# Stick-breaking attention by sigmoids and a scan of products, with transposed weights copied by two engines

### What is the reference?

```python
def stick_breaking_attention(q, k, v):
    """q, k, v: (B, L, H, Dh). A[t,s] = beta_ts * prod_{s<j<t}(1 - beta_tj), s < t."""
    ...
    for i in range(seq // Q_BLOCK):
        ...
        z = jnp.einsum('bqhd,bkhd->bhqk', q[:, q0:kv_len], k[:, :kv_len]).astype(jnp.float32) * scale
        ...
        causal = k_pos < q_pos
        log_beta = jax.nn.log_sigmoid(z)
        log_1m = jnp.where(causal, log_beta - z, 0.0)
        later = lax.cumsum(log_1m, axis=3, reverse=True) - log_1m
        w = jnp.where(causal, jnp.exp(log_beta + later), 0.0)
        outs.append(jnp.einsum('bhqk,bkhd->bqhd', w.astype(v.dtype), v[:, :kv_len]))
```

### Which lines change?

Scores are now computed with queries on the partitions and keys along the rows, one block of 128 queries of a head pair at a time (block n = 4p + i has 128(i+1) keys; 32 blocks in all). ScalarE takes two sigmoids of a block, of z into `beta` and of -z in place in PSUM. VectorE scans the latter from the last key to the first, a running product (one scan for each head). GpSimd multiplies `beta` by the product shifted by one key. TensorE transposes the weights, 128 by 128 at a time, into bank 4 (first head) and bank 5 (second head); ScalarE copies the first, VectorE the second into `ww`, and the values product reads them there. The triangle of sums, the softplus and the splits are gone.

```diff
+TURN_BANK, SPREAD_BANK = 4, 6
+def score_bank(n):
+    return 2 - n % 2 * 2
+def keys(n):
+    return P * (n % 4 + 1)
+def left_done(n):
+    return n + 1 + max(0, n - 3)
+def turned_done(n):
+    return 2 * n + 5 if n < 29 else n + 33
+def scores(K, n):
+    b = score_bank(n)
+    return K.psum[:, b:b + 2, 0:keys(n)]
+def beta(K, n):
+    return K.beta[n % 3].rearrange("p (e c) -> p e c", e=2)[:, :, 0:keys(n)]
...
+def scores_pe(K, pe, n):
+    p, i = n // 4, n % 4
     pe.wait_ge("kq", 8 + p + 1)
-    pe.wait_ge("mk", 5)
-    i = 3 * p + part
-    for ii in (i,) if part == 0 else (i, i + 1):
-        for b in part_banks(ii):
-            take(pe, b, ("wg", weighed(ii)))
-    if part == 0:
-        for j in (1, 3):
-            for e in range(2):
-                _, o, n = BLOCK[j]
-                pe.e.matmul(part_psum(K, i)[:, e, o:o + n], K.kT[heads[e], p, j * P:(j + 1) * P],
-                            K.qT[heads[e], p, j * P:T], start=(j == 1), stop=False, skip_group_check=True)
-        for e in range(2):
-            diag = part_psum(K, i)[:, e, :].rearrange("p (a c) -> p a c", c=P)[:, 0:4:3, :]
-            mm = pe.e.matmul(diag, K.idb[:, :], K.mkb[:, :].unsqueeze(1).broadcast_to([P, 2, P]), start=False,
-                             stop=False, skip_group_check=True)
-        mm.then_inc(K.S["sc"], 1)
-        return
-    for j, e in ((2, 0), (0, 1), (0, 0), (2, 1)):
-        ii = i if j == 2 else i + 1
-        n = BLOCK[j][2]
-        if (j, e) == (2, 1):
-            pe.wait_ge("pe", pe.n)
-        mm = pe.e.matmul(part_psum(K, ii)[:, e, 0:n], K.kT[heads[e], p, j * P:(j + 1) * P], K.qT[heads[e], p, j * P:T],
-                         start=(j == 0 or e == 0), stop=False, skip_group_check=True)
-        if (j, e) == (2, 0):
-            mm.then_inc(K.S["pe"], pe.up())
-    pe.e.matmul(part_psum(K, i)[:, :, 0:P], K.idb[:, :], K.mkb[:, :].unsqueeze(1).broadcast_to([P, 2, P]), start=False,
-                stop=False, skip_group_check=True).then_inc(K.S["sc"], 1)
+    pe.wait_ge("mk", 4)
     for e in range(2):
-        mm = pe.e.matmul(part_psum(K, i + 1)[:, e, 0:P], K.idb[:, :], K.mkb[:, :], start=False, stop=False,
+        take(pe, score_bank(n) + e, ("rem", left_done(n)))
+    for e in range(2):
+        r = slice(64 * e, 64 * e + 64)
+        pe.e.matmul(scores(K, n)[:, e, :], K.qT[r, p, i * P:(i + 1) * P], K.kT[r, p, 0:keys(n)], start=True, stop=False,
+                    skip_group_check=True)
+    for e in range(2):
+        mm = pe.e.matmul(scores(K, n)[:, e, i * P:(i + 1) * P], K.mkb[:, :], K.idb[:, :], start=False, stop=True,
                          skip_group_check=True)
     mm.then_inc(K.S["sc"], 1)
...
+def sigmoid_act(K, act, n):
+    z = scores(K, n)
+    act.wait_ge("sc", n + 1)
+    act.wait_ge("trn", n - 2)
+    act.other("sigmoid")
+    act.e.activation(beta(K, n), z, ACT.Sigmoid).then_inc(K.S["act"], act.up())
+    act.e.activation(z, z, ACT.Sigmoid, scale=-1.0).then_inc(K.S["sgm"], 1)
+def remain_dve(K, dve, n):
+    z, out = scores(K, n), K.left[n % 2]
+    dve.wait_ge("sgm", n + 1)
+    dve.wait_ge("wgt", n - 1)
+    dve.wait_ge("mk", 4)
     for e in range(2):
-        for n in range(2):
-            pe.e.matmul(z[:, e, 128:512], ones, B[n][:, e, 0:384], start=False, stop=False, skip_group_check=True)
-            pe.e.matmul(z[:, e, 256:512], ones, C[n][:, e, :], start=False, stop=False, skip_group_check=True)
-            pe.e.matmul(z[:, e, 384:512], ones, B[n][:, e, 384:512], start=False, stop=False, skip_group_check=True)
+        mm = dve.e.tensor_tensor_scan(out[:, e, 0:keys(n)][:, ::-1], z[:, e, :][:, ::-1],
+                                      K.zero[:, 0:1].broadcast_to([P, keys(n)]), 1.0, ALU.mult, ALU.add)
+    mm.then_inc(K.S["rem"], 1)
+def weigh_pool(K, pool, n):
+    k = keys(n)
+    w = beta(K, n)[:, :, 0:k - 1]
+    pool.wait_ge("rem", left_done(n))
+    pool.e.tensor_tensor(w, w, K.left[n % 2][:, :, 1:k], ALU.mult).then_inc(K.S["wgt"], 1)
+def turn1_pe(K, pe, n):
+    take(pe, TURN_BANK, ("wg", n + 1))
+    take(pe, TURN_BANK + 1, ("rem", turned_done(n)))
+    pe.wait_ge("wgt", n + 1)
     for e in range(2):
-        pe.e.matmul(z[:, e, :], own, A[0][:, e, :], start=False, stop=False, skip_group_check=True)
-    pe.wait_ge("spl", i + 3)
-    for e in range(2):
-        mm = pe.e.matmul(z[:, e, :], own, A[1][:, e, :], start=False, stop=True, skip_group_check=True)
-    mm.then_inc(K.S["sums"], 1)
+        for j in range(n % 4 + 1):
+            c = slice(j * P, (j + 1) * P)
+            mm = pe.e.transpose(K.bank[TURN_BANK + e][:, c], beta(K, n)[:, e, c], K.con("ident"))
+    mm.then_inc(K.S["trn"], 1)
+def turned_act(K, act, n):
+    p, i = n // 4, n % 4
+    act.wait_ge("trn", n + 1)
+    act.wait_ge("mix", p - 1)
+    act.wait_ge("hbc", 16)
+    act.e.activation(K.ww[:, p % 2, 0, i:4 * i + 1:3, :],
+                     K.bank[TURN_BANK][:, 0:keys(n)].rearrange("p (j c) -> p j c", c=P),
+                     ACT.Copy).then_inc(K.S["wg"], 1)
+def turned_dve(K, dve, n):
+    p, i = n // 4, n % 4
+    dve.wait_ge("trn", n + 1)
+    dve.wait_ge("mix", p - 1)
+    dve.wait_ge("hbc", 16)
+    dve.e.tensor_copy(K.ww[:, p % 2, 1, i:4 * i + 1:3, :],
+                      K.bank[TURN_BANK + 1][:, 0:keys(n)].rearrange("p (j c) -> p j c", c=P)).then_inc(K.S["rem"], 1)
 def mix_pe(K, pe, p):
     take(pe, 7, ("xl", 8 * 5 + p + 1))
-    pe.wait_ge("wg", 3 * p + 3)
+    pe.wait_ge("wg", 4 * p + 4)
+    pe.wait_ge("rem", turned_done(4 * p + 3))
     pe.wait_ge("vt", 8)
-    for j in (0, 1, 3, 2):
-        part, o, n = BLOCK[j]
+    for j in range(4):
         for e in range(2):
-            w = part_of(K.ww, part)[:, e, o:o + n]
+            w = K.ww[:, p % 2, e, 4 * j:3 * j + 4, :].rearrange("p i c -> p (i c)")
             v = K.Vt["w_kv"][:, j, (2 * p + e) * 64:(2 * p + e + 1) * 64]
-            mm = pe.e.matmul(K.bank[7][64 * e:64 * e + 64, j * P:T], v, w, start=(j == 0), stop=(j == 2),
+            mm = pe.e.matmul(K.bank[7][64 * e:64 * e + 64, j * P:T], v, w, start=(j == 0), stop=(j == 3),
                              skip_group_check=True)
     mm.then_inc(K.S["mix"], 1)
...
-LATE_HEADS = {2: ((0, 0), (1, 1)), 3: ((2, 5), (3, 6))}
+LATE_HEADS = {7: 0, 9: 1, 11: 2, 13: 3}
 def att1_pe(K, pe):
@@ -1373,32 +1312,35 @@
     product_pair(K, pe, "b_w_q", (0, 1), (4, 5), x, (("hcp", 9), ("hcp", 10)))
     for n in range(10, 16):
         product(K, pe, "b_w_q", n - 8, 4 + n % 4, x, ("hcp", n + 1),
-                between=(2, lambda K, pe: scores_pe(K, pe, 0, 0)) if n == 14 else None)
+                between=(2, lambda K, pe: scores_pe(K, pe, 0)) if n == 14 else None)
         if n == 12:
             head_sums_pe(K, pe, 2, 3)
         if n == 13:
             for j in range(4):
                 head_spread_pe(K, pe, 2, j, j)
         if n == 14:
-            scores_pe(K, pe, 0, 1)
-    scores_pe(K, pe, 1, 0)
-    for p in range(8):
-        sums_pe(K, pe, p, 0)
-        if p == 0:
+            scores_pe(K, pe, 1)
+    for t in range(2, 32):
+        scores_pe(K, pe, t)
+        if t == 2:
             head_sums_pe(K, pe, 3, 7)
-        sums_pe(K, pe, p, 2)
-        if p < 7:
-            scores_pe(K, pe, p + 1, 1)
-            if p + 1 in LATE_HEADS:
-                for j, bank in LATE_HEADS[p + 1]:
-                    head_spread_pe(K, pe, 3, j, bank)
-            mix_pe(K, pe, p)
-        if p < 6:
-            scores_pe(K, pe, p + 2, 0)
+        if t in LATE_HEADS:
+            head_spread_pe(K, pe, 3, LATE_HEADS[t], SPREAD_BANK)
+        if t >= 3:
+            turn1_pe(K, pe, t - 3)
+        if t % 4 == 0 and t >= 8:
+            mix_pe(K, pe, t // 4 - 2)
+    turn1_pe(K, pe, 29)
     x = x_of(K, pe, 5)
     last = product_steps(K, pe, "b_w_o", (0, 1), (2, 3), x, (("h", 17), ("h", 18)))
-    for k in range(4):
-        next(last)
+    next(last)
+    turn1_pe(K, pe, 30)
+    mix_pe(K, pe, 6)
+    next(last)
+    next(last)
+    turn1_pe(K, pe, 31)
+    next(last)
+    next(last)
     mix_pe(K, pe, 7)
     for k in last:
         pass
@@ -1409,8 +1351,6 @@
...
-            softplus_act(K, act, 0)
+            sigmoid_act(K, act, 0)
         if n == 15:
-            softplus_act(K, act, 1)
-            softplus_act(K, act, 2)
+            sigmoid_act(K, act, 1)
         head_square_act(K, act, n)
-    for p in range(8):
-        if p:
-            softplus_act(K, act, 3 * p + 1)
-            softplus_act(K, act, 3 * p + 2)
-        if p < 7:
-            softplus_act(K, act, 3 * p + 3)
-        weigh_act(K, act, 3 * p + 1)
-        weigh_act(K, act, 3 * p)
-        if p == 0:
+    for t in range(2, 35):
+        if t < 32:
+            sigmoid_act(K, act, t)
+        if t == 4:
             head_rsqrt_act(K, act, 3)
-        else:
-            mixed_act(K, act, p - 1)
-        weigh_act(K, act, 3 * p + 2)
+        if t >= 3:
+            turned_act(K, act, t - 3)
+        if t % 4 == 1 and t >= 9:
+            mixed_act(K, act, t // 4 - 2)
...
+    for t in range(1, 35):
```

(120 more changed lines are left out.)

### Where does the old version spend its time?

The page is one execution under the profiler, slowest core; times in us unless marked ns, Lnnn a source line. Parts: engine busy times, 40 slices in busy tenths (PEclk is TensorE's granted clock), DMA queues, the critical chain, the costliest instruction groups (busy, mean ns, idle before and its releaser), DMA issues.

```text
span 1972.3 us, 27125 instructions
## 1 busy us (share of the span) xinstructions
PE 1940.5 (98%) x10176; PEld 1582.1 (80%) x10176; DVE 1470.6 (75%) x2123; ACT 953.6 (48%) x1541; POOL 454.8 (23%) x471
## 2 busy tenths in 40 slices
PE   9999999999999999999999999999999999999997
PEld 6777878898897776787889889788888888886666
DVE  8995477877785449757786778778778778437985
ACT  5574343333344348733333335565555555236774
POOL 4131100570171000010066036124333331000002
PEclk9999999999999999999999999999999999999998
DMA  8465322243233220022324224322222223322112
GB/s 291 112 140 161 106 77 97 64 145 92 75 108 117 87 95 11 1 88 86 99 75 145 86 70 115 91 71 59 86 85 77 81 65 107 98 79 72 36 38 75
DMA packets 84546, 180.57 MB, mean 92 GB/s; under 512 B 18240, under 2 KB 33984, under 8 KB 84416
## 3 DMA queue, kind: packets, MB, share of 16 engines
q1 hardware_dynamic: 80848, 172.08, 29.1%
q0 software_dynamic: 3424, 6.23, 1.2%
q10 hardware_dynamic: 144, 0.52, 0.1%
HBM read 171.53 MB, written 7.27 MB: 91 GB/s over the span
## 4 chain that ended last, share of the span: by engine, by line
PE 68%; DVE 18%; ACT 6%; issue 6%; DMA 1%; SPq 0%; DVEq 0%; ACTq 0%
PE psum L522 12%; PE psum L525 12%; PE psum L523 12%; DVE wl L418 3%; ACT wh L406 3%; PE psum L462 3%; PE psum L459 3%; PE psum L460 3%; PE psum L563 2%; PE psum L566 2%; PE psum L564 2%; PE psum L544 2%; PE psum L1090 1%; PE psum L1092 1%; PE psum L1091 1%
## 5 line engine op out<-in xcount | busy, mean ns | idle before, releaser
L418 DVE TENSOR_TENSOR wl<-raw,wh 128x1024 fp32r<-128x1024 f32 (+3 forms) x359 | 430.8, 1203 | 255.1 <-ACT wh L406 254.2
L522 PE MATMUL psum<-xh,wh 128*128 128x512 f32 x1376 | 543.2, 395 | 1.8 <-DVE xl L641 1.8
L525 PE MATMUL psum<-xh,wl 128*128 128x512 f32 x1376 | 537.0, 390 | 2.5 <-DVE wl L418 2.5
L523 PE MATMUL psum<-xl,wh 128*128 128x512 f32 x1376 | 535.7, 389 | 0.0
L406 ACT ACTIVATE wh<-raw 128x1024 fp32r<-128x1024 f32 (+3 forms) x359 | 345.0, 964 | 291.1 <-PE psum L525 98.9
L522 PEld LDWEIGHTS psum<-xh,wh 128*128 128x128 f32 x1376 | 258.4, 188 | 61.2 <-ACT wh L406 2.6
L525 PEld LDWEIGHTS psum<-xh,wl 128*128 128x128 f32 x1376 | 258.3, 188 | 60.2 <-DVE wl L418 6.3
L523 PEld LDWEIGHTS psum<-xl,wh 128*128 128x128 f32 x1376 | 258.4, 188 | 55.2 <-issue 2.4
L431 POOL TENSOR_TENSOR raw<-raw 128x256 f32<-128x256 f32 x78 | 74.0, 949 | 441.1 <-DMA raw<-d_w 441.1
L462 PE MATMUL psum<-fh,wl 128*128 128x256 f32 x546 | 154.9, 284 | 1.8 <-DVE wl L418 1.6
L459 PE MATMUL psum<-fh,wh 128*128 128x256 f32 x546 | 154.7, 283 | 1.2 <-DVE fl L965 1.0
(11 more groups left out here) (548 smaller groups left out, 3710.3 us busy)
## 6 DMA issues: line engine op xcount, KB each, us to landing
raw<-d_w SPq DMA_DIRECT2D x224, 512.0 KB, 3.6
raw<-d_w SPq DMA_DIRECT2D x126, 256.0 KB, 2.7
Mt<-d_kd SPq DMA_DIRECT2D x64, 64.0 KB, 2.5
raw<-d_w SPq DMA_DIRECT2D x8, 320.0 KB, 2.9
bc<-d_bc SPq DMA_DIRECT2D x8, 256.0 KB, 4.5
d_ud<-ust SPq DMA_DIRECT2D x8, 256.0 KB, 2.6
U<-d_ud POOLq DMA_DIRECT2D x64, 32.0 KB, 2.4
d_yd<-HY SPq DMA_DIRECT2D x64, 32.0 KB, 2.1
```

What stands on the lines that cost most here:

```text
L418: dve.e.tensor_tensor(K.wl[n % NH][:, 0:w], K.raw[n % RAW][:, o:o + w], K.wh[n % NH][:, 0:w].bitcast(F32), ALU.subtract).then_inc(K.S["lo" ...
L522: pe.e.matmul(b[:, :], WH[:, o:o + P], XH, start=(k == k0), stop=False)
L523: pe.e.matmul(b[:, :], WH[:, o:o + P], XL, start=False, stop=False)
L525: mm = pe.e.matmul(b[:, :], WL[:, o:o + P], XH, start=False, stop=(k == k1 - 1))
```

### What were the times without the change?

| | before |
|---|---|
| median of 3 runs | 1973.13 us (1972.97 to 1973.66) |
| the profiled execution's own time | 1974.07 us |
| its span | 1972.3 us |
| TensorE busy | 1940.5 us (98%) |
| VectorE busy | 1470.6 us (75%) |
| ScalarE busy | 953.6 us (48%) |
| GpSimd busy | 454.8 us (23%) |
| mean granted TensorE clock | 0.997 |

### Did it help?

Run time went up by 3.8%.

The changed kernel takes 2048.01 us, median of 4 runs (2046.75 to 2048.36), against 1973.24 us for the kernel before in the same session. The ratio is 1.0378, with a 95% interval of 1.0360 to 1.0396. The forecast had the side right and the size wrong: 2006 us, with 2040 us as its upper bound.

A forecast was written before the change was run, and what follows sets the result against it. A closed serial chain through the engines was taken to bound the head-pair loop, 14.6 us a pair against 10.9: about 28 us more in all, plus some 5 us for a lowered clock, giving 2006 us, range 1986 to 2040.

The forecast's parts named there:

- That busy time falls and the time still grows: Loop over eight head pairs: TensorE falls to about 8 us, VectorE to about 9, yet a pair takes 14.6 against 10.9.
- From one scan to the next but one the chain is serial: Head-pair loop: scan, copy, transposes, scores, two sigmoids, scan run serially, with the values product; 14.6 us a pair against 10.9.
- The forecast of 14.6 us a pair: Serial chain, blocks of 256 and 512 keys: scans 3.7, copies 0.8, transposes 1.7, scores 1.8, sigmoids 3.3, values product 2.3, handing over 1.
- The clock: Part of the head-pair loop: TensorE idles some 3 us at a stretch, so its granted clock drops to 0.66; some 5 us more.
- The start: First head pairs: no values product stands between, so the loop costs about 28 us more in all.
- VectorE's 9 us set the pace: Head-pair loop, other side: blocks overlap better, giving back 8 times 1.9 us, about 1958 us; faster by over 0.2% had chance 0.12.

### Why was the prediction right in its side and too small?

- **Main cause.** The changed attention runs one block of 128 queries at a time: scan on VectorE, its copy of an older block, transposes on TensorE, sigmoids on ScalarE, next scan. A head pair takes 20.2 to 22.1 us instead of 10.9 (12.8 and 11.7 in the first two), though TensorE is busy for only 59% of the loop and VectorE for 42%. The chain is closed by two things together, three buffers for the sigmoids (the sigmoids of a block wait until TensorE has transposed the weights of the block three before it) and VectorE's copy placed behind its scan (those transposes wait until the copy has freed their bank). With a fourth buffer alone the kernel took 2014.4 us, with the copy ahead of the scan alone 2005.2 us, with both 1977.4 us, where the changed kernel took 2048.0 and the kernel before 1973.2. So 70.6 of the 74.8 us hang on these two waits (the low clock that follows from the idling among them), and not on the new instructions.

- **That busy time falls and the time still grows** was right for VectorE and ScalarE and not for TensorE. The forecast had TensorE at about 8 us a pair and VectorE at about 9. VectorE went from 9.8 to 10.2 us down to 8.3, ScalarE from 9.2 to 9.9 down to 7.1; but TensorE went from 10.7 up to 11.7 to 11.8 us, at a clock of 0.75. With both waits opened and the clock at 1.00 it was 8.4 to 8.8 us. Most costs taken from elsewhere in the trace held: a scan of 512 columns was forecast at 1.22 us and the two of a block took 2.34 us, overlapped; two sigmoids of 512 columns took 0.60 and 0.59 us. The 20 transposes of a pair, forecast at 2.8 us, took 3.6 us in the changed kernel's loop, and 2.9 us where the clock was 1.00. The Trainium skill, page "DVE: opcode table, instruction layouts, handler registers and perf-mode slots", section "Datapath and trigger behaviour", says that the built-in scan of two tensors runs at half throughput; this trace agrees roughly, with 1.22 us for 512 columns against 0.68 us for a tensor_tensor of the same size.

- **"From one scan to the next but one the chain is serial"** is the step that failed. The forecast saw that the transposes wait for a copy that stands behind a scan, and let the next scan's sigmoids run ahead, since their scores do. It overlooked that the sigmoids also write a buffer, the third of three, which those same transposes must have read first. The chain therefore runs from one scan to the very next, and a pair took 20.2 us where the forecast had 14.6. The forecast of 14.6 us a pair comes near the kernel with the fourth buffer, in which the sigmoids wait for scores as I had assumed: 15.2 to 16.5 us a pair, at a clock still lowered, and 2014.4 us in all.

- **The clock** was named and undersized. The forecast gave it some 5 us. It was 0.57 to 0.92 in every window of 12 us from 756 to 900 us, and in that state the values product takes 3.7 to 4.5 us instead of 2.4, and four transposes 1.08 instead of 0.63. With products of constants put into TensorE's idle time, which held the clock at 1.00, a pair took 17.8 us instead of 20.3, so the low clock is worth, by an estimate from this, about 20 us over eight pairs. It follows in the main from the waiting: with both waits opened, and no filler, the clock was 0.98 to 1.00 in every window from 768 us on but one (0.87 from 780 to 792 us). The Trainium skill, page "TensorE: Matmul & The Clock Gate", section "HAM oscillation — how this bites in real kernels", tells of a kernel that waits for DMA between bursts of matmuls and starts each burst at the lower clock; the windows of the changed kernel, 0.57 to 0.92 with waits of 2 to 5 us before the transposes, agree.

- **The start and the tail.** The forecast took some time off for the first pairs, which have no values product between their transposes. The first pair whose length the scans show, without one, took 20.8 us all the same, at a clock of 0.74. The tail was left out of the sum. The output product's first two column blocks now hold the last transposes and one more values product. They took 19.7 us instead of 13.7, 6 us of the loss; 4.6 us of that remain when both waits are open.

- **"VectorE's 9 us set the pace"**, the way in which it would have ended faster at 1958 us, gave a length of pair near to that of the kernel with both waits opened: its last pairs take 9.99 us against 10.9. That VectorE sets the pace there is not shown: of 9.99 us it is busy for 8.1 and TensorE for 8.4 to 8.8. Nor is anything gained, as that kernel took 1977.4 us: its first values product starts 10.1 us later than in the kernel before, the sixth still 7.5 us later, and the two after it lie in the output product, whose first two column blocks take 4.6 us more. What delays the start was not tried by itself.

### What carries over to other kernels?

For each buffer that an engine writes, write down who must have read it and what that reader waits for, and follow the chain round until it closes; the number of blocks that it spans divides its length, and one wait left out of it turned a forecast of 14.6 us a pair into 20.2 measured. An in-order engine that issues the release of a shared buffer behind a long operation of a newer block puts that operation into everybody's loop: put the short release first. And if every engine is busy for under 60% of a stretch, look for the closed chain before weighing instructions.

### What did the runs show that I had not expected?

- The two repairs are worth 33.6 and 42.8 us alone and 70.6 us together, nearly their sum, though I had expected either to open most of the loop. The granted clock rises with each (a mean over the run of 0.977, 0.984, 0.988 and 0.995).
- A product of 512 columns in plain 32-bit floats takes two records and 0.87 us of TensorE at full clock, where the kernel's products of 512 columns in the rounded 32-bit format start 0.23 us apart. Filler that was sized at half of the 0.87 us made the changed kernel 25 us slower.
- Transposes follow the granted clock: four of them took 1.08 us in the changed kernel and 0.63 us with the clock held at 1.00.
